# The coefficients of the S5 layer computed by GpSimd and ScalarE one layer ahead

## The edit

The small operations that VectorE did in the S5 stage go to GpSimd: dt and the angles (`s5_angles_pool`) behind GpSimd's work for mLSTM, the powers and the coefficients (`s5_coefs_pool`) during the feed-forward, and the first 16 entries of the tables (`s5_base_pool`) behind them. ScalarE's exponential of dt stands in mLSTM, its other exponential and the two sines between the second and the third step of the feed-forward; there VectorE takes the reciprocal. Combined operations of VectorE are written as two on GpSimd. The tiling of B times abar gets its own tile (scratch 9, cleared too), which the tables use afterwards; C is tiled and transposed first. The loads of B and C start three normalised half rows earlier. Other scratch tiles are moved to `hT_` and within `small`.

```diff
-        def glu_steps_of(eng, g, one):
+        def glu_steps_of(eng, g, one, beside=None):
             for s in range(2):
                 one(eng, g, s)
+            if beside:
+                beside(eng)
             with eng.Fori(0, g.loops) as i:
...
+                        act.wait_ge(sem("s5_steps"), 1)
+                        a.activation(s5["dt"], s5["dt"], ACT.Exp).then_inc(sem("s5_acts"), 1)
+                        act.wait_ge(sem("s5_acts"), done("s5_acts"))
             head_norm_act(act, "ml", ml_o, ml_tmp, st_h, lambda t: taken("ml", "o", 4 * t + 3))
...
             pool.wait_ge(sem("ml_gate"), done("ml_gate"))
+            s5_angles_pool(pool)
...
-        s5_bst = scr(3).rearrange("p (r j g c) -> p r j g c", r=2, j=S5_TILES, g=2)
+        s5_bst, s5_bst_a = (scr(n).rearrange("p (r j g c) -> p r j g c", r=2, j=S5_TILES, g=2) for n in (3, 9))
-        s5_tab, s5_w, s5_g = two_quads(4), two_quads(6), two_quads(7)
+        s5_tab, s5_w, s5_g = two_quads(9), two_quads(6), two_quads(7)
...
-            for k, (name, src) in enumerate((("bTa", b16), ("cT", c16), ("bT", b16))):
+            for k, (name, src) in enumerate((("cT", c16), ("bTa", a16), ("bT", b16))):
                 pe.wait_ge(sem("s5_bcT"), k + 1)
...
+        def s5_turns_act(act):
+            a = act
+            act.wait_ge(sem("s5_steps"), 2)
+            a.activation(s5["mag"], s5["tmp"], ACT.Exp).then_inc(act_step, 1)
+            act.wait_ge(act_step, act_steps.next())
+            a.activation(s5["sin"], s5["r"], ACT.Sin).then_inc(act_step, 1)
+            act.wait_ge(act_step, act_steps.next())
+            a.activation(s5["half"], s5["r"], ACT.Sin, scale=0.5).then_inc(sem("s5_acts"), 1)
+            act.wait_ge(sem("s5_acts"), done("s5_acts"))
+
+        def s5_den_dve(dve):
+            v = dve
+            dve.wait_ge(sem("s5_steps"), 2)
+            v.reciprocal(s5["den"], s5["den"]).then_inc(sem("s5_den"), 1)
+            dve.wait_ge(sem("s5_den"), done("s5_den"))
+
+        def s5_angles_pool(pool):
+            g = pool
+            dt, th_, n_, r_, tmp, den = (s5[k] for k in ("dt", "th", "n", "r", "tmp", "den"))
+            pool.wait_ge(sem("s5_ldt_landed"), 16)
...
+            pool.wait_ge(sem("s5_acts"), 1)
+            g.tensor_tensor(th_, s5_aim, dt, ALU.mult).then_inc(pool_step, 1)
+            pool.wait_ge(pool_step, pool_steps.next())
...
+        def s5_coefs_pool(pool):
+            g = pool
+            pool.wait_ge(sem("s5_acts"), 2)
...
+            for k in range(7):
+                c, s = s5_pow[:, 0, k, :], s5_pow[:, 1, k, :]
+                c2, s2 = s5_pow[:, 0, k + 1, :], s5_pow[:, 1, k + 1, :]
+                g.tensor_tensor(c2, c, c, ALU.mult).then_inc(pool_step, 1)
+                pool.wait_ge(pool_step, pool_steps.next())
...
+                g.tensor_tensor(dst, dst, tmp, op).then_inc(sem("s5_pow"), 1)
+                pool.wait_ge(sem("s5_pow"), done("s5_pow"))
+
+            s5_base_pool(pool)
...
         def s5_pool(pool):
             g = pool
-            pool.wait_ge(sem("ln_done"), LN_PARTS * (S5_TURN - 1))
-            g.dma_start(s5_ldt[:, :], W["s5_log_dt_2"][0].partition_broadcast(P)).then_inc(sem("s5_ldt_landed"), 16)
-            pool.wait_ge(sem("ln_done"), LN_PARTS * S5_TURN)
+            pool.wait_ge(sem("ln_done"), LN_PARTS * (S5_TURN - 1) + 1)
...
             for q in range(KT):
+                if q == 0:
+                    pool.wait_ge(psum_ready, job("s5", "bTa", 3))
                 if q >= 2:
                     pool.wait_ge(sem("s5_x"), q - 1)
...
         def s5_dve(dve):
             v = dve
             for i in range(2):
                 unit_low(dve, plan["s5_in"] + i)
-            dve.wait_ge(sem("s5_ldt_landed"), 16)
...
+            dve.wait_ge(sem("s5_pow"), 2)
...
+            v.memset(scr(9), 0.0).then_inc(dve_step, 1)
+            dve.wait_ge(dve_step, dve_steps.next())
             v.memset(scr(3), 0.0).then_inc(dve_step, 1)
             dve.wait_ge(dve_step, dve_steps.next())
+            unit_low(dve, plan["s5_in"] + 2)
             dve.wait_ge(sem("s5_landed"), 16 * 4)
...
             dve.wait_ge(sem("s5_bcT"), done("s5_bcT"))
-            dve.wait_ge(psum_ready, job("s5", "bTa", 3))
-            b_tiles(cr, ci)
+            unit_low(dve, plan["s5_in"] + 3)
...
+            b_tiles(s5_bst_a, car, cai)
+            b_tiles(s5_bst, cr, ci)
...
-            glu_act(act, ffn[1])
+            glu_act(act, ffn[1], s5_turns_act)
...
-            glu_dve(dve, ffn[1])
+            glu_dve(dve, ffn[1], s5_den_dve)
```

More of the change, by code:

```diff
@@ L363, in hT_parts @@
             high, low = (scr_r(b).rearrange("p (j t) -> p j t", j=KT) for b in (6, TURN_LO[n]))
+            if n == S5_TURN:
+                return scr_r(4).rearrange("p (j t) -> p j t", j=KT), low
             return (high if n in HG_LN + GLU_LN else hT_r), low
@@ L688, in glu_ahead_dve, with glu_act, glu_dve @@
             glu_low(dve, g, "up", 0)
[L690 to L694, removed]
+        def glu_act(act, g, beside=None):
+            glu_steps_of(act, g, glu_act_step, beside)
+        def glu_dve(dve, g, beside=None):
+            glu_steps_of(dve, g, glu_dve_step, beside)
         def wait_glu(g):
@@ L2649, in ml_pool @@
             g.dma_start(ml_w, W["mlstm_norm_w_2"][0].partition_broadcast(P)).then_inc(sem("ml_w_landed"), 16)
+            g.dma_start(s5_ldt[:, :], W["s5_log_dt_2"][0].partition_broadcast(P)).then_inc(sem("s5_ldt_landed"), 16)
             g.memset(ml_v[:, 0, :, HD:], 1.0).then_inc(pool_step, 1)
@@ L2796, in build @@
         s5_Ca_tmp = scr(7, 1024).rearrange("p (m c) -> p m c", c=2 * S5_C)
-        s5_lag0 = scr(9, 256, 512).rearrange("p (q c) -> p q c", q=KT)
+        s5_lag0 = hT_[:, 0, 0:256].rearrange("p (q c) -> p q c", q=KT)
         s5_oT = [x.rearrange("p (j t) -> p j t", j=KT) for x in (scr_r(0), scr_r(3))]
@@ L2800, in build @@
         names = ("dt", "mag", "th", "n", "r", "sin", "half", "den", "cr", "ci", "tmp", "nr")
-        s5 = {k: small[:, 288 + 32 * i:320 + 32 * i] for i, k in enumerate(names)}
-        s5_parity = small[:, 700:702]
+        s5 = {k: small[:, 336 + 32 * i:368 + 32 * i] for i, k in enumerate(names)}
+        s5_parity = small[:, 282:284]
         s5_pow = sb("s5_pow", [P, 2, 8, S5_TILES])
         s5_ldt = small[:, 704:704 + S5_G]
-        s5_pt = scr(9, 512).rearrange("p (r a t) -> p r a t", r=2, a=QT)
+        s5_pt = hT_[:, 0, 512:1024].rearrange("p (r a t) -> p r a t", r=2, a=QT)
         S5_DOUBLED = 4
         S5_BASE = 1 << S5_DOUBLED
-        s5_base_pt = scr(9, 512).rearrange("p (r a t) -> p r a t", r=2, a=S5_TILES)
-        s5_base = scr(9, 1024, 1024).rearrange("p (r a t) -> p r a t", r=2, a=S5_TILES)
+        s5_base_pt = hT_[:, 0, 512:1024].rearrange("p (r a t) -> p r a t", r=2, a=S5_TILES)
+        s5_base = hT_[:, 0, 1024:2048].rearrange("p (r a t) -> p r a t", r=2, a=S5_TILES)
         def declare_s5():
             t = tiles_of("u", 4, "act")
-            for name in ("bTa", "cT", "bT"):
+            for name in ("cT", "bTa", "bT"):
                 t += tiles_of(name, 4, "act")
@@ L2828, in s5_pe @@
             project_channels(pe, "s5", "u", 4, base, hT_parts(S5_TURN), turned(S5_TURN))
-            b16 = scr(3).rearrange("p (m n) -> p m n", n=P)
-            c16 = scr(5).rearrange("p (m n) -> p m n", n=P)
-            for k, (name, src) in enumerate((("bTa", b16), ("cT", c16), ("bT", b16))):
+            b16, a16, c16 = (scr(n).rearrange("p (m n) -> p m n", n=P) for n in (3, 9, 5))
+            for k, (name, src) in enumerate((("cT", c16), ("bTa", a16), ("bT", b16))):
                 pe.wait_ge(sem("s5_bcT"), k + 1)
@@ L2894, in s5_act @@
             a = act
[L2895 to L2904, removed]
             for i in range(4):
@@ L2912, in s5_act @@
                     unit_high(act, plan["s5_in"] + 2 + i)
-            for name, dst in (("bTa", s5_BT_a), ("cT", s5_CT), ("bT", s5_BT)):
+            for name, dst in (("cT", s5_CT), ("bTa", s5_BT_a), ("bT", s5_BT)):
                 for i in range(4):
@@ new lines, in s5_den_dve @@
+        def s5_den_dve(dve):
[7 more added lines that the diff above has]
+            pool.wait_ge(sem("s5_ldt_landed"), 16)
+            l2 = s5_ldt[:, :].rearrange("p (j g) -> p j g", g=2)
+            g.tensor_copy(dt[0:64, :], l2[0:64, :, 0]).then_inc(pool_step, 1)
+            pool.wait_ge(pool_step, pool_steps.next())
+            g.tensor_copy(dt[64:P, :], l2[64:P, :, 1]).then_inc(sem("s5_steps"), 1)
+            pool.wait_ge(sem("s5_steps"), done("s5_steps"))
+            g.tensor_tensor(den, s5_are, s5_are, ALU.mult).then_inc(pool_step, 1)
+            pool.wait_ge(pool_step, pool_steps.next())
+            g.tensor_tensor(tmp, s5_aim, s5_aim, ALU.mult).then_inc(pool_step, 1)
+            pool.wait_ge(pool_step, pool_steps.next())
+            g.tensor_tensor(den, den, tmp, ALU.add).then_inc(pool_step, 1)
+            pool.wait_ge(pool_step, pool_steps.next())
+            pool.wait_ge(sem("s5_acts"), 1)
```

(208 more changed lines are left out.)

## The program it belongs to

```python
def _s5_mixer(x, w_in, a_re, a_im, log_dt, b_re, b_im, c_re, c_im, d_skip, w_out):
    u = (x @ w_in).astype(f32)
    dt = jnp.exp(log_dt.astype(f32))[:, None]
    mag = jnp.exp(a_re * dt)
    abar_re = mag * jnp.cos(a_im * dt)
    abar_im = mag * jnp.sin(a_im * dt)
    nr = abar_re - 1.0
    ni = abar_im
    den = a_re * a_re + a_im * a_im
    coef_re = (nr * a_re + ni * a_im) / den
    coef_im = (ni * a_re - nr * a_im) / den
    bbar_re = coef_re[..., None] * b_re - coef_im[..., None] * b_im
    bbar_im = coef_re[..., None] * b_im + coef_im[..., None] * b_re
    ...
    # h[t] = abar * h[t-1] + bbar u[t] (complex), y = Re(h c) + d_skip * u
    y = jax.nn.gelu(y).astype(x.dtype)
    za, zb = jnp.split(y @ w_out, 2, axis=-1)
    return za * jax.nn.sigmoid(zb)
```

## Baseline

| what | value |
|---|---|
| median of 3 runs | 3031.07 us (3029.19 to 3031.32) |
| the profiled execution, its span | 3036.98 us, 3035.4 us |
| TensorE busy in the span | 2816.0 us (93%) |
| VectorE busy | 1557.3 us (51%) |
| ScalarE busy | 911.9 us (30%) |
| GpSimd busy | 214.0 us (7%) |
| 2220 to 2240 us: TensorE, VectorE, GpSimd busy of 20 us | 9.41, 18.38, 16.70 us |
| 2020 to 2100 us (feed-forward): TensorE, VectorE, ScalarE, GpSimd busy of 80 us | 80.00, 50.32, 37.98, 0.00 us |

### Its profile

One profiled execution on the slowest core, in us unless ns is written; L12 is line 12 of the kernel. 1 busy time (PEld: TensorE's weight loads), 2 busy tenths in 40 slices (PEclk: granted clock), 3 DMA queues, 4 the chain that ended last, 5 costly groups with the idle time before them and its releaser, 6 DMA issues.

```text
span 3035.4 us, 41561 instructions
## 1 busy us (share of the span) xinstructions
PE 2816.0 (93%) x16726; PEld 2081.6 (69%) x16728; DVE 1557.3 (51%) x2133; ACT 911.9 (30%) x1020; POOL 214.0 (7%) x309
## 2 busy tenths in 40 slices
PE   8888999999899999998898999999969999999998
PEld 8787444444685444443797888888756878898887
DVE  7865211111673111111677656676589575576754
ACT  4523111110441101100533444444320344353442
POOL 2000000000000000000021000000066000012000
PEclk9998999999999999999999999999978999999999
DMA  9204799999636999999533554345520345542550
GB/s 316 99 1 167 324 422 422 422 422 417 214 126 265 422 422 422 422 422 400 188 111 110 181 192 150 120 160 189 180 70 1 102 161 183 165 141 82 167 182 26
DMA packets 274118, 681.86 MB, mean 225 GB/s; under 512 B 10984, under 2 KB 207856, under 8 KB 223296
## 3 DMA queue, kind: packets, MB, share of 16 engines
q1 hardware_dynamic: 266080, 639.79, 56.7%
q0 software_dynamic: 7904, 40.19, 3.7%
HBM read 678.88 MB, written 1.05 MB: 224 GB/s over the span
## 4 chain that ended last, share of the span: by engine, by line
PE 63%; DMA 18%; DVE 15%; issue 2%; ACT 1%; SPq 0%; POOL 0%; DVEq 0%; ACTq 0%; POOLq 0%
DMA ring<-moe_w 17%; PE psum L571 11%; PE psum L1684 8%; PE psum L334 7%; PE psum L587 7%; PE psum L318 6%; PE psum L572 5%; PE psum L348 5%; PE psum L1709 3%; PE psum L1667 1%; PE psum L2272 1%; DVE scratch L3181 1%; DVE ring_r L286 1%; DVE scratch L847 1%; DVE h L503 1%
## 5 line engine op out<-in xcount | busy, mean ns | idle before, releaser
L571 PE MATMUL psum<-scratch_r,scratch_r 128*128 128x512 f32 x1408 | 499.1, 399 | 1.7 <-DVE scratch_r L431 1.6
L1684 PE MATMUL psum<-ring,scratch 128*64 128x512 f32 x2016 | 450.2, 595 | 42.7 <-DMA ring<-moe_w 42.7
L572 PE MATMUL psum<-scratch_r,ring_r 128*128 128x256 f32 x1408 | 395.3, 281 | 0.0
L1684 PEld LDWEIGHTS psum<-ring,scratch 128*64 128x64 f32 x2016 | 146.6, 137 | 320.3 <-issue 316.3
L571 PEld LDWEIGHTS psum<-scratch_r,scratch_r 128*128 128x128 f32 x1408 | 264.5, 188 | 70.3 <-DVE scratch_r L431 5.0
L627 DVE TENSOR_TENSOR ring_r<-ring,scratch_r 128x2048 fp32r<-128x2048 f32 x132 | 294.8, 2285 | 19.4 <-ACT scratch_r L620 19.2
L1883 DVE SCALAR_TENSOR_TENSOR hT_r<-psum,small,hT_r 128x512 fp32r<-128x512 f32 x66 | 46.5, 746 | 453.5 <-ACT hT_r L1822 453.5
L572 PEld LDWEIGHTS psum<-scratch_r,ring_r 128*128 128x128 f32 x1408 | 265.9, 189 | 1.4
L620 ACT CAST scratch_r<-ring 128x2048 fp32r<-128x2048 f32 x132 | 247.1, 1913 | 60.6 <-PE psum L587 60.4
L286 DVE TENSOR_TENSOR ring_r<-ring,scratch_r 128x2048 fp32r<-128x2048 f32 x88 | 203.2, 2321 | 102.2 <-ACT scratch_r L281 100.9
L587 PE MATMUL psum<-scratch_r 128*128 128x512 f32 x704 | 218.9, 392 | 2.4 <-DVE scratch_r L669 2.4
(11 more groups left out here) (522 smaller groups left out, 4192.9 us busy)
## 6 DMA issues: line engine op xcount, KB each, us to landing
ring<-moe_w SPq DMA_DIRECT2D x372, 1024.0 KB, 20.4
ring<-ffn_w_gate_up SPq DMA_DIRECT2D x88, 1024.0 KB, 5.1
ring<-ffn_w_down SPq DMA_DIRECT2D x44, 1024.0 KB, 4.8
ring<-hgrn_w_in SPq DMA_DIRECT2D x32, 1024.0 KB, 5.6
scratch<-moe_w POOLq DMA_DIRECT2D x24, 1024.0 KB, 11.2
ring<-a_w_in SPq DMA_DIRECT2D x16, 1024.0 KB, 13.1
ring<-mlstm_w_in SPq DMA_DIRECT2D x12, 1024.0 KB, 5.3
ring<-kv_w SPq DMA_DIRECT2D x8, 1024.0 KB, 12.1
```

Of the source, the lines that this page charges most:

```text
L571: pe.matmul(bank, w[0][:, j, fc], both[:, :, j, :], start=(j == 0), stop=False)
L572: mm = pe.matmul(bank[:, 0:T], w[1][:, j, fc], both[:, 0, j, :], start=False, stop=(j == KT - 1))
L1684: mm = pe.matmul(psum[c, k, :], xg[:, j, c], ws[x][:, i, k, :], start=(j == 0), stop=(j == KT - 1))
```

## Expected

VectorE was taken to set the time at the start of S5, with GpSimd's first table the limit after the change. The loop starting 13.6 us earlier gave 3031 - 14 = 3017 us, between 3010 and 3023.

## Timing with the edit

New time over old: 0.9949, so faster.

| | median | lowest to highest | runs |
|---|---|---|---|
| before, measured beside it | 3031.20 us | 3029.19 to 3035.75 us | 6 |
| changed | 3016.16 us | 3013.99 to 3019.30 us | 6 |

The ratio is 0.9949, with a 95% interval of 0.9936 to 0.9962: the kernel became about 15 us faster.

A forecast was written before the change was run, and what follows sets the result against it.

The forecast's parts named there:

- The small operations: Start of the S5 stage: two blocks of VectorE operations, 14.8 and 6.2 us, leave for GpSimd one layer earlier.
- VectorE at the loop near 2240 to 2243 us: S5 stage: VectorE alone would come to the state loop about 21 us earlier than before.
- The first table as the new limit: S5 stage: GpSimd's first table, waiting for a transpose of B, ends at 2247.5 and starts the loop, 13.6 us earlier.
- The transposes of C and B done near 2232 us: TensorE in S5: four projection units of 5.8 us from 2201 end near 2226, the transposes near 2232; table 15.5 us.
- the 18 us that were named as the upper end: Whole change: with less interference the gain is up to 18 us.
- The table of the second pass ready at about the end of the first: S5 loop: by the same spacing, the second pass's table comes at about the end of the first pass.
- No cost in the feed-forward: Feed-forward stage: TensorE fully busy, ScalarE has slack for about 4.6 us beside 38 of 80 busy; counted nothing to 1 us.
- Two or three table loads on ScalarE: Feed-forward stage: ScalarE gets two or three table loads of 1.28 us and three small functions, about 4.6 us.
- The sum: Whole kernel: 3031 - 14 = 3017 us.
- The way to a slower kernel: Late transpose, first table no earlier, feed-forward stalled by ScalarE's 4.6 us and GpSimd's operations: 3038 us; slower 0.03.

## Looking back

### Why the prediction was right

Predicted were 3017 us, measured 3016.16 us. The main cause of the outcome is that about 21 us of tiny dependent operations left VectorE's path at the start of the S5 stage: with them put back on VectorE, and all else of the change kept, the kernel took 3035.10 us, beside 3030.43 us for the kernel before; with them moved and the order of before kept it took 3016.25 us. Step by step:

- The small operations, sized at 14.8 and 6.2 us: right. Putting them back moved the end of VectorE's preparation from 43.1 to 64.4 us, counted from the start of the stage, by 21.3 us. The first of the two blocks holds 51 operations and not some sixty, which changes nothing in its length.
- VectorE at the loop near 2240 to 2243 us: forecast somewhat too late. It was done at 2238.5 us, in a trace in which the stage began 1.2 us later. The terms that were off are the tilings, whose length was taken over from the kernel before, where GpSimd worked at the same time: the first tiling of B took 7.6 us there and 5.8 us in the changed kernel, where GpSimd idles.
- The first table as the new limit: right. VectorE idled 7.61 us for it, and with the table in a tile of its own the kernel took 3007.28 us. VectorE's preparation ended 23.8 us sooner in the stage than before (43.1 against 66.9 us); 16.2 us of this were got, and 7.6 us went into the wait. The wait stems from the tile that the table shares with the transposed B: in a tile of its own the table was done at 2214.6 us, over 25 us ahead of the loop.
- The transposes of C and B done near 2232 us, and then 15.5 us for the table: the first was sized too long, the second nearly right. The transposes ended at 2229.9 us, as the projection ended at 2225.5 and 32 transposes took 4.53 us. Counted from the start of the stage this is some 3.3 us sooner, half of it in the projection and half in the transposes. The table took 16.1 us. So the loop started 16.2 us earlier in its stage than before and not 13.6 us, within the 18 us that were named as the upper end.
- The table of the second pass ready at about the end of the first, by the same 15.5 us: sized too long. It took 10.9 us (2246.07 to 2256.96 us) and was ready 2.6 us ahead of its pass.
- No cost in the feed-forward: right. From layer norm to layer norm it took 193.83 us before and 193.86 us changed. Two or three table loads on ScalarE were forecast; its timeline in the changed kernel shows three around the new functions, and a fourth at the next Silu.

```profile
2031.41 1.28 ACT L2943 ACT_TABLE_LOAD   x1
...
2032.96 1.28 ACT L2945 ACT_TABLE_LOAD   x1
...
2035.00 1.28 ACT L622 ACT_TABLE_LOAD   x1 [0.25 <-ACT small L2947]
2036.29 5.53 ACT L622 CAST scratch_r<-ring 128x2048 fp32r<-128x2048 f32 x3
2041.95 0.59 ACT L643 COPY scratch<-psum 128x512 f32<-128x512 f32 x1
2042.56 1.28 ACT L645 ACT_TABLE_LOAD   x1
```

The casts end at 2041.8 and the next copy starts at once, where in the kernel before this copy had waited 3.72 us for TensorE:

```profile
2040.71 0.59 ACT L641 COPY scratch<-psum 128x512 f32<-128x512 f32 x1 [3.72 <-PE psum L572]
```

The slack just held it, and TensorE lost nothing, as the window of the feed-forward shows (changed kernel, TensorE first, 80.00 of 80 us, as before):

```profile
2020.00:2100.00 80.00, 80.00 (x424) 68.21 (x423) 52.46 (x43) 43.74 (x40) 44.83 (x83) 1.00 0.57 187
```

- The sum: 14 us predicted, 15.0 us by the medians, 17.5 us by the stage in the two traces. Of the 17.5, 1.2 us are the output projection behind the loop, at a granted clock of 0.97 instead of 0.94; the interval of the medians (12 to 19 us) holds all three numbers. That the median came within 1 us of the forecast is partly luck, for the start of the loop was 2.6 us off. The way to a slower kernel, a transpose that comes so late that the table ends no earlier than before, and a stalled feed-forward, did not occur: neither half of it.

### What to carry to other kernels

Work that depends on weights alone can leave the engine that sets a stage for an idle one a stage earlier, even where that engine needs more instructions for it; what counts is the path, not the busy shares. After such a move, look for what the freed engine meets next: here it was a table whose tile was shared with a transposed operand, and a free half tile was worth another 6.6 us at the end of the loop (8.9 us by the medians, 3016.16 and 3007.28 us). Durations read from rows where VectorE and GpSimd work at once can be too long for a stage in which one of them falls silent: a tiling went from 7.6 to 5.8 us.

### What the hardware showed that was not expected

GpSimd's short operations took the pace of VectorE's long ones. In the changed kernel six 128x64 operations of the first table took 1.18 to 1.23 us each while VectorE ran operations of 1.22 us on two SBUF inputs; the same operations took 0.29 to 0.32 us in the second table, beside VectorE operations that read PSUM. With the first table built 30 us earlier, in a tile of its own, they took 0.29 to 0.32 us as well, and two 128x128 ones stretched to 2.45 and 2.39 us beside two splits of VectorE (4.70 us for both). A table of some 11 us (2246.07 to 2256.96) became one of 16 us that way. The Trainium skill, page "SBUF — State Buffer", section "SBUF: two separate sides", says that VectorE operations with two SBUF inputs and GpSimd operations that read SBUF exclude one another for a whole instruction; by that rule a chain of short GpSimd operations gets one turn for each operation of VectorE, and the traces agree, with 1.2 us a turn. In one point they do not: VectorE's operations beside that chain took 1.22 to 1.23 us, and as long with GpSimd silent (in the kernel with the coefficients moved and the order of before), so there GpSimd's turns cost VectorE nothing that the trace shows. Elsewhere VectorE does slow, as the scans of the changed kernel show: eight took 5.14 us in pass 0, beside GpSimd's second table, and 3.63 us in the last pass, where GpSimd was silent.

```profile
2251.30 5.14 DVE L3206 TENSOR_TENSOR_SCAN scratch<-small,scratch 128x128 f32<-128x128 f32 x8
...
2350.01 3.63 DVE L3206 TENSOR_TENSOR_SCAN scratch<-small,scratch 128x128 f32<-128x128 f32 x8
```
